# Two-layer diffusion transformer on one core: which chunks of the mLSTM projection are computed ahead of the layer norm, and where gates and modulation rows stand behind it

### What is the reference?

```python
# end of layer 0
x = _layer_norm(ALPHA * x + ml[5] * ffn(...), ln_g[0, 1], ln_b[0, 1])
# start of layer 1, its modulation from c
ml = jnp.split(silu(c) @ mod_w[1] + mod_b[1], 6)
h = x * (1.0 + ml[1]) + ml[0]
qk, v, og, g = split(h @ w_in)           # 1024 | 1024 | 1024 | 32 columns
qk = silu(centred_conv(qk, conv_w, conv_b))   # width 3 along the tokens
q, k = split(qk)                         # 512 columns each: 4 chunks of 128
...                                      # g: gate rows, log-sigmoid, running sums and maxima
y = mlstm(q, k, v, g)
x = _layer_norm(ALPHA * x + ml[2] * (sigmoid(og) * head_norm(y)) @ w_out, ...)
```

### What does the change do?

It takes query chunk 2, too, from the un-normalised residual, as a pass of its own behind the sums of the norm; sets the norm's sums behind six of the eight steps of chunks 0 and 1 instead of three; takes all mean subtractions of this norm to DVE (two of eight were POOL's), and the three `late_query` calls in between its multiplications; runs the gate product step by step with query chunk 3 lagging three steps; loads the first two key chunks' weights ahead of modulation 3 and puts that modulation's rows behind key chunk 5. ACT zeroes the gate weights (POOL did) and prepares them ahead of the norm.

```diff
-    N_FX, N_Q, MOD_PRE = 4, 2, 3
-    FX_ORDER, LN_AFTER = (2, 3, 0, 1), 3
+    N_FX, N_Q, MOD_PRE = 4, 3, 3
+    FX_ORDER, LN_AFTER = (2, 3, 0, 1), 6
...
-    LAG = 2
+    LAG = 3
...
-    SUB_DVE, LEAD = KD - 2, 3
+    SUBS, LEAD = (KD - 2, KD, KD - 2), 3
...            # SyncE
-        sp.wait_ge(prod, BASE[1][0]["prod"])
-        for k in range(MOD_PRE):
-            sp.dma_start(mod_pre[:, k, :], ...).then_inc(mod_pre_in, 16)
         for i, f in enumerate(FX_ORDER):
             ...
+        sp.wait_ge(prod, BASE[1][0]["prod"])
+        for k in range(MOD_PRE):
+            sp.dma_start(mod_pre[:, k, :], ...).then_inc(mod_pre_in, 16)
         mod_units(1, 2, MOD_PRE)
-        mod_units(1, 3)
         for i in range(N_FX, N_IN1):
-            n = NB["in1"] + i
+            n = unit_at("in1", i)
+            if i == N_FX + 2:
+                mod_units(1, 3)
...            # TensorE
+        def q_part(f, k):
+            for w, z, st, sp_ in ((0, zqhi, k == 0, False), (0, zqlo, False, False), (1, zqhi, False, k == KD - 1)):
+                for a, b, at in Q_MM:
+                    mm = pe.matmul(q_bank(f)[:, at:at + b - a], fx_chunk(f, w, k), z[:, k, a:b], start=st, stop=sp_)
+            return mm
...
         for k in range(KD):
             if k == LN_AFTER:
                 ln_sums(1)
             pe.wait_ge(zq_lo, k + 1)
-            for f in range(N_Q):
...
+            for f in range(2):
+                mm = q_part(f, k)
...
-        pe.wait_ge(ln_mean, 2)
-        pe.wait_ge(ln_var, 2)
         pe.wait_ge(mod_pre_in, 16 * MOD_PRE)
         ...
-        mod_rows_stacked(1, 2, rows2, MOD_PRE, KD - 1)
+        pe.wait_ge(ln_mean, 2)
+        for k in range(KD):
+            mm = q_part(2, k)
+        mm.then_inc(ffn_tile, 1)
+        mod_rows_stacked(1, 2, rows2, MOD_PRE, KD)
...
-        rest = [(1, 2, rows2, KD - 1)] + [(1, 3, rows3, k) for k in range(KD)]
+        pe.wait_ge(gate_lo, 1)
+        pe.wait_ge(ln_var, 2)
         for k in range(KD + LAG):
             if k < KD:
                 pe.wait_ge(input_lo, 2 * KD + k + 1)
-            for f, kf in ((2, k), (3, k - LAG)):
-                ... mm = m_chunk(f, kf)
-            if k < len(rest):
-                l, g, rows, n = rest[k]
-                mod_rows_stacked(l, g, rows, n, n + 1)
-        pe.wait_ge(gate_lo, 1)
-        pe.wait_ge(late_q, 2)
-        for k in range(KD):
-            mm = project(PS[1], wg[:, 0, k, :], wg[:, 1, k, :], hT1[:, k, :], hlo1[:, k, :], k == 0, k == KD - 1, ALL_SEGS)
-        mm.then_inc(gate_mm, 1)
-        mod_columns(1, 2, rows2)
+                mm = project(PS[3], wg[:, 0, k, :], wg[:, 1, k, :], hT1[:, k, :], hlo1[:, k, :], k == 0, k == KD - 1, ALL_SEGS)
+                if k == KD - 1:
+                    mm.then_inc(gate_mm, 1)
+            if k >= LAG:
+                if k == LAG:
+                    pe.wait_ge(late_q, 1)
+                mm = m_chunk(3, k - LAG)
+        mm.then_inc(ffn_tile, 1)
         for f in range(4, 8):
+            if f == 4:
+                pe.wait_ge(late_q, 3)
             ...
             for k in range(KD):
                 mm = m_chunk(f, k)
+                if f == 4 and k == 4:
+                    mod_columns(1, 2, rows2)
+                if f == 6 and k == 5:
+                    mod_columns(1, 3, rows3)
             mm.then_inc(unit_done, 1)
+            if f == 5:
+                mod_rows_stacked(1, 3, rows3)
...            # ScalarE: splits of the last two query weights one step earlier, gate weights ahead of the norm
-                        if l == 0 and m in (3, 5):
+                        if l == 0 and m in (2, 4):
                             fx_split(2 + m // 4)
...
             if l == 0:
+                gate_weights()
                 layer_norm(1)
...            # VectorE
             if l == 0:
                 square_sum(1, KD - 1)
+                zq_low(KD - 2)
                 zq_low(KD - 1)
-                layer_norm(1, lambda k: low_chunk(2, k, hT1, hlo1, hlo1_raw))
                 dve.wait_ge(gate_hi, 1)
                 ...                         # low parts of the gate weights
-                for f in range(N_Q):
-                    late_query(f)
-                mod_rows_stacked(1, 2, PS[2][:, T:])
+                layer_norm(1, lambda k: low_chunk(2, k, hT1, hlo1, hlo1_raw), between=lambda k: late_query(k // 2 - 1) if k in (2, 4, 6) else None, lag=1)
+                mod_rows_stacked(1, 2, PS[1][:, T:])
...            # GpSimd
-                        pool.memset(wg[:, :, :, :].bitcast(F32), 0.0).then_inc(gate_zero, 1)
...
-            if l == 0:
-                pool.wait_ge(zq_lo, KD)
-                layer_norm(1)
```

More of the change, by code:

```diff
@@ L161, in build @@
     onec = sb("onec", [P, 1])
-    qc = again[:, 56:60].rearrange("p (f n) -> p f n", f=2)
-    gb = again[:, 60:61]
+    qc = again[:, 56:62].rearrange("p (f n) -> p f n", f=3)
+    gb = again[:, 62:63]
     _, qsB = under(("qsB_pad", [P, 2 * T], F32), ("qsB", [P, 2, T], F32R))
@@ L372, in fx_w @@
     def fx_w(f, part):
-        if f < N_Q:
-            return w_unit(w_place(f + 2), part)
-        return fx0_w[:, part] if f == N_Q else (fx1_hi, fx1_lo)[part][:, :, :]
+        if f < 2:
+            return w_unit(w_place(f), part)
+        return fx0_w[:, part] if f == 2 else (fx1_hi, fx1_lo)[part][:, :, :]
     def fx_chunk(f, part, k):
@@ L479, in build @@
         BASE.append(base)
-    N_FX, N_Q, MOD_PRE = 4, 2, 3
-    FX_ORDER, LN_AFTER = (2, 3, 0, 1), 3
+    N_FX, N_Q, MOD_PRE = 4, 3, 3
+    FX_ORDER, LN_AFTER = (2, 3, 0, 1), 6
     STAGES = (("mod00", KD), ("mod01", KD), ("in0", N_IN0), ("mod03", KD), ("mod04", KD), ("mod02", KD), ("mod10", KD),
-              ("mod11", KD), ("mod05", KD), ("mod14", KD), ("mod15", KD), ("out0", N_OUT), ("ffn0", N_FFN + N_FX), ("mod12", KD - MOD_PRE), ("mod13", KD), ("in1", N_IN1 - N_FX),
+              ("mod11", KD), ("mod05", KD), ("mod14", KD), ("mod15", KD), ("out0", N_OUT), ("ffn0", N_FFN + N_FX), ("mod12", KD - MOD_PRE), ("in1", 2), ("mod13", KD), ("in1_rest", N_IN1 - N_FX - 2),
               ("out1", N_OUT), ("ffn1", N_FFN))
@@ L511, in build, with unit_at, done_at @@
         table["in1"] -= N_FX
+    def unit_at(stage, i):
+        return NB[stage] + i + (KD if stage == "in1" and i >= N_FX + 2 else 0)
+    def done_at(stage, i):
+        return UB[stage] + i + 1 + (KD if stage == "in1" and i >= N_FX + 2 else 0)
     MOD_AT = {}
@@ L531, in q_bank, with late_row @@
     def q_bank(f):
-        return PS[(0, 1, 2, 3, 0, 2, 3, 0)[f]]
+        return PS[(0, 1, 2, 0, 2, 1, 3, 0)[f]]
+    def late_row(f):
+        return li[:, f, 0:LAT] if f < 2 else mq[:, f, :]
     def q_made(f):
@@ L770, in slot_waits @@
         for f in range(N_FX):
-            if f < N_Q:
-                waits["fx", f, 0] = latest(last[2 * w_place(f + 2) + b] for b in range(2))
-            elif f == N_Q:
+            if f < 2:
+                waits["fx", f, 0] = latest(last[2 * w_place(f) + b] for b in range(2))
+            elif f == 2:
                 waits["fx", f, 0] = ((prod, BASE[1][0]["prod"]),)
@@ L913, in _ @@
         ffn_units(0)
-        sp.wait_ge(prod, BASE[1][0]["prod"])
-        for k in range(MOD_PRE):
-            sp.dma_start(mod_pre[:, k, :], mod_w[1, k * P:(k + 1) * P, 2 * D:3 * D]).then_inc(mod_pre_in, 16)
         w_in = m_w_in[0].rearrange("(k p) n -> p k n", p=P)
@@ L921, in _ @@
             unit(n, view(n % RING, KD), w_in[:, :, f * P:(f + 1) * P])
+        sp.wait_ge(prod, BASE[1][0]["prod"])
+        for k in range(MOD_PRE):
+            sp.dma_start(mod_pre[:, k, :], mod_w[1, k * P:(k + 1) * P, 2 * D:3 * D]).then_inc(mod_pre_in, 16)
         mod_units(1, 2, MOD_PRE)
-        mod_units(1, 3)
         for i in range(N_FX, N_IN1):
-            n = NB["in1"] + i
+            n = unit_at("in1", i)
+            if i == N_FX + 2:
+                mod_units(1, 3)
             slot_free(n)
@@ L1454, in _ @@
             pe.wait_ge(zq_lo, k + 1)
-            for f in range(N_Q):
-                for w, z, st, sp_ in ((0, zqhi, k == 0, False), (0, zqlo, False, False), (1, zqhi, False, k == KD - 1)):
-                    for a, b, at in Q_MM:
-                        mm = pe.matmul(q_bank(f)[:, at:at + b - a], fx_chunk(f, w, k), z[:, k, a:b], start=st, stop=sp_)
+            for f in range(2):
+                mm = q_part(f, k)
                 if k == KD - 1:
                     mm.then_inc(ffn_tile, 1)
-        rows2, rows3 = PS[2][:, T:], PS[3][:, T:]
-        pe.wait_ge(ln_mean, 2)
-        pe.wait_ge(ln_var, 2)
+        rows2, rows3 = PS[1][:, T:], PS[0][:, T:]
         pe.wait_ge(mod_pre_in, 16 * MOD_PRE)
@@ L1480, in _ @@
                 pe.wait_ge(input_lo, 2 * KD + k + 1)
-            for f, kf in ((2, k), (3, k - LAG)):
[L1482 to L1487, removed]
-            if k < len(rest):
-                l, g, rows, n = rest[k]
-                mod_rows_stacked(l, g, rows, n, n + 1)
-        pe.wait_ge(gate_lo, 1)
-        pe.wait_ge(late_q, 2)
```

(100 more changed lines are left out.)

### What does the profiler show before the change?

One profiled execution on the slowest core, in us unless ns is written; L12 is line 12 of the kernel. 1 busy time (PEld: TensorE's weight loads), 2 busy tenths in 40 slices (PEclk: granted clock), 3 DMA queues, 4 the chain that ended last, 5 costly groups with the idle time before them and its releaser, 6 DMA issues. The chain is left out here.

```text
span 1804.5 us, 25317 instructions
## 1 busy us (share of the span) xinstructions
PE 1709.8 (95%) x10068; PEld 1436.5 (80%) x10068; DVE 998.3 (55%) x1622; ACT 746.3 (41%) x1151; POOL 855.4 (47%) x491
## 2 busy tenths in 40 slices
PE   4999999999899999999999997999978999999997
PEld 2888767755487889999999995877767879889886
DVE  2133345666567866464646679850287885333354
ACT  1531323655434853232323346452435583333344
POOL 1342212166536366464544651342335757566475
PEclk8999999999999999999999999999989999999999
DMA  9312242265412121212122243322201323333231
GB/s 349 89 47 59 59 140 94 94 185 172 135 47 71 47 70 59 82 56 84 49 78 63 71 132 127 101 59 70 59 1 47 94 70 118 94 94 115 72 117 59
DMA packets 189515, 163.81 MB, mean 91 GB/s; under 512 B 17742, under 2 KB 168494, under 8 KB 189398
## 3 DMA queue, kind: packets, MB, share of 16 engines
q1 hardware_dynamic: 187616, 160.92, 29.3%
q10 hardware_dynamic: 1782, 1.28, 0.2%
HBM read 160.08 MB, written 2.10 MB: 90 GB/s over the span
## 5 line engine op out<-in xcount | busy, mean ns | idle before, releaser
L3214 POOL TENSOR_TENSOR wsplit<-wsplit_raw,wsplit 128x512 fp32r<-128x512 f32 x108 | 149.8, 1407 | 118.4 <-DVE wsplit_raw L2753 105.6
L2584 DVE SCALAR_TENSOR_TENSOR xT<-ps,modc,xT 128x512 f32<-128x512 f32 (+1 forms) x168 | 104.1, 657 | 150.0 <-PE ps L1036 128.0
L1036 PE MATMUL ps<-us_a,wsplit 128*128 128x512 f32 x864 | 179.9, 355 | 3.1 <-DVE us_a L2854 1.7
L3199 POOL TENSOR_TENSOR wsplit<-ring,wsplit 128x1024 fp32r<-128x1024 f32 (+1 forms) x48 | 112.3, 2353 | 112.3 <-ACT wsplit L1918 112.3
L1036 PEld LDWEIGHTS ps<-us_a,wsplit 128*128 128x128 f32 x864 | 142.2, 188 | 27.8 <-DVE us_a L2854 2.4
L1036 PE MATMUL ps<-h,wsplit 128*128 128x512 f32 x720 | 156.0, 377 | 1.0 <-DVE hu L2677 1.0
L1930 ACT ACTIVATE wsplit<-wsplit_raw 128x512 fp32r<-128x512 f32 x108 | 68.4, 633 | 204.0 <-DVE wsplit_raw L2753 204.0
L1036 PE MATMUL ps<-us_b,wsplit 128*128 128x512 f32 x720 | 151.1, 354 | 1.7 <-DVE us_b L2854 1.7
L1036 PEld LDWEIGHTS ps<-h,wsplit 128*128 128x128 f32 x720 | 127.8, 188 | 26.1 <-DVE hu L2677 1.2
L3214 POOL TENSOR_TENSOR wsplit<-ring,wsplit 128x512 fp32r<-128x512 f32 x81 | 115.4, 1436 | 61.0 <-ACT wsplit L1930 61.0
L1036 PEld LDWEIGHTS ps<-us_b,wsplit 128*128 128x128 f32 x720 | 118.4, 188 | 21.5 <-DVE us_b L2854 2.1
(11 more groups left out here) (495 smaller groups left out, 3959.8 us busy)
## 6 DMA issues: line engine op xcount, KB each, us to landing
ring<-in_ffn_w_in SPq DMA_DIRECT2D x88, 512.0 KB, 3.8
ring<-in_mod_w SPq DMA_DIRECT2D x77, 512.0 KB, 4.5
ring<-in_ffn_w_out SPq DMA_DIRECT2D x40, 512.0 KB, 3.4
ring<-in_m_w_in SPq DMA_DIRECT2D x24, 512.0 KB, 3.7
ring<-in_ab_w_in SPq DMA_DIRECT2D x21, 512.0 KB, 3.9
mod_rest<-in_mod_w SPq DMA_DIRECT2D x10, 512.0 KB, 15.8
ring<-in_ab_w_out SPq DMA_DIRECT2D x8, 512.0 KB, 4.3
ring<-in_m_w_out SPq DMA_DIRECT2D x8, 512.0 KB, 4.0
```

The costliest lines, as they stand in the source:

```text
L1036: mm = pe.matmul(dst[:, a:b], w, h[:, a:b], start=st, stop=sp_)
L2584: ins = dve.scalar_tensor_tensor(xT[:, m, a:b], pair[:, a:b], modc[:, l, g, m, v:v + 1], xT[:, m, a:b], ALU.mult, ALU.add)
L3199: pool.tensor_tensor(down_unit(l, g, q, 1), down_ring(l, g, q), down_unit(l, g, q, 0).bitcast(F32), ALU.subtract).then_inc(lo_made, 1)
L3214: pool.tensor_tensor(w_op(l, p, o, 1), src, w_op(l, p, o, 0).bitcast(F32), ALU.subtract).then_inc(s_lo, 1)
```

### What were the times without the change?

| | |
|---|---|
| median of 3 runs | 1812.77 us |
| lowest, highest | 1802.86, 9325.23 us |
| the profiled execution's own time | 1806.19 us |
| its span in the trace | 1804.5 us |
| mean granted TensorE clock | 0.985 |
| busy: PE, DVE, POOL, ACT | 1709.8, 998.3, 855.4, 746.3 us |

### What was expected?

The prediction took DVE to set the pace where the change acts, with PE waiting. Key chunk 4 starting 4.6 us earlier cancels 4.9 us for modulation 3's units: 1805 us against the profiled 1806, range 1797 to 1814.

### What happened to the run time?

New time over old: 1.0053, so slower.

The changed kernel is slower: 1818.26 us median of 6 runs (1815.13 to 1820.34), against 1810.68 us of the kernel before on the same chip. One of the 6 executions of the kernel before took 9325 us and is in no ratio; the other five have a median of 1808.59 us. Against these the ratio is 1.0053, 95% interval [1.0037, 1.0069], about 9.6 us: within 2%, as forecast, but outside the range of 1797 to 1814. The profiled execution has a span of 1817.1 us at a mean granted clock of 0.978; before it was 1804.5 us at 0.985.

What follows compares the result with a forecast made beforehand.

Steps and rivals of the forecast that it cites:

- The holes around the norm are filled by a third query chunk: Around the norm, in two windows where PE is busy 1.84 and 1.61 of 4 us, query chunk 2 fills the holes.
- The norm's first multiplication stays at about the same time, since faster subtractions pay for ACT's gate weights: The norm's start on DVE: about 1108.2 us; subtractions shrink from 4.34 us toward 3 x 0.95, ACT's delay offsets it.
- DVE then needs 25.4 us and ends at 1133.6; key chunk 4 starts at 1137.4: DVE's norm stage: 21 operations, 20 us, plus late queries, 5.4 us; PE then needs 3.8 us, chunk 4 wins 4.6 us.
- The eight units come back behind key chunk 5 at 0.61 us each, 4.9 us: Behind key chunk 5: modulation 3's eight units, until now hidden in chunks 2 and 3, cost 4.9 us, cancelling 4.6 won.
- DVE's convolutions pace as before behind that: Behind key chunk 5, DVE's convolutions and gate scans pace as before, starting at most a microsecond or two earlier.
- The strongest way to a slower time is the norm's chain, with a falling clock: Late queries and modulation 2 stall the norm chain, PE waits another 10 us, clock drops, convolutions slip: 1845 us, chance 0.02.

### Why was the prediction wrong?

The main cause of the 9.6 us is that the eight weight units of modulation 3 were put in one burst behind key chunk 5. The weights stream through a ring of four slots. Four units were there, the other four were loaded while PE waited for them (4.7 us), and key chunk 6's weights, next in the ring, were loaded and split after them (4.85 us more). The whole took 14.7 us instead of the 4.9 us of the units' own work, and the first nine products of chunk 6 ran at half clock, 0.64 instead of 0.35 us, 2.6 us more. Put on the kernel before, this part alone cost as much as the whole change (ratio 1.0063); with this part wholly put back, its loads, its units and DVE's copy of its rows, and all else as changed, the kernel took 0.9987 of before. The sum nearly closes: from the FFN's end to the first transpose of the gate rows the changed kernel takes 10.5 us more. 14.7 and 2.6 us are the burst and the half clock, 3.8 us go off since key chunk 4 starts that much earlier by this count, and 3.1 us are waits behind chunk 4's start that only the kernel before has (2.2 and 0.9 us): 10.4 us.

Step by step:

- *The holes around the norm are filled by a third query chunk.* Right for the first (the 4 us from 1096): PE is busy 4.00 of 4 us where it was 1.84. The second (from 1112) stays, 1.98 against 1.61.
- *The norm's first multiplication stays at about the same time, since faster subtractions pay for ACT's gate weights.* Too careful: three subtractions began 2.8 us earlier (1101.1 against 1103.9), took 2.69 us without POOL beside them instead of 4.34, and the multiplication came at 1104.3 instead of 1108.2. The Trainium skill, GPSIMD Engine Reference, section 1 (Specifications), says that GpSimd's way to SBUF is shared with VectorE and that VectorE instructions with two SBUF inputs contend for it; these durations agree. The gain was lost at once: the first high part of the normalised input waited 2.97 us on ACT until the third query chunk was made (1109.4), a wait that the prediction did not count.
- *DVE then needs 25.4 us and ends at 1133.6; key chunk 4 starts at 1137.4.* The end came out right, 1133.3, by luck: DVE began 3.9 us earlier than the sum and took 29.0 us, 3.6 more. It stood 2.65 us for that first high part, and its last two low parts took 4.01 us instead of 1.9. From there PE needed 6.4 us to chunk 4, not 3.8, and started it at 1139.7: it still had half of the step before to do, and from 1134 to 1136 it ran at a granted clock of 0.50.
- *The eight units come back behind key chunk 5 at 0.61 us each, 4.9 us.* This is the step that failed. 0.61 us is the price of a unit that lies in SBUF. Before the change the units were used one every 2.1 us, and PE waited 0.5 us for a load in all; in the burst the price is the ring's: use, free, load, land, and then the same again for the weights queued behind. The eight units and the wait behind them held PE for 14.7 us, three times the forecast term. The prediction took a duration from a place where loads were hidden to a place where they weren't.
- *DVE's convolutions pace as before behind that.* The prediction saw no wait there, but the change had made one: DVE's copy of modulation 3's rows now stands behind a convolution in its program. In the changed kernel it doesn't show, since PE comes too late to notice. With the burst spread over chunks 4 and 5, PE waited 4.7 us for it and the ratio was still 1.0019; with the units back among the gate steps but the copy left late, it waited 8.9 us, ratio 1.004. That is why the parts don't add up: 1.0063 for the move alone and 1.004 for the rest with the late copy, 1.0053 together.
- *The strongest way to a slower time is the norm's chain, with a falling clock.* The clock did fall there: its mean was 0.67 from 1118 to 1124 us and 0.81 from 1130 to 1136, with stretches at 0.50. But with modulation 3 wholly put back, and the norm's stage as changed, the kernel took 0.9987 [0.9974, 1.0] of before, though PE then waited 5.2 us at the last gate step. That stage was not the loss.

With both waits taken away, the units spread and the copy early, the kernel took 1801.33 us, 0.9961 [0.9945, 0.9976] of before. Of the 5.1 us by which its trace is shorter, the stretch of the change gives 1.3; the rest lies behind it, where the granted clock was higher, and isn't shown to be the change's. So the other parts cost nothing and won little; the loss came of the place of one.

Half a clock behind a wait: in the burst of the changed kernel PE waited 2.77, 0.66 and 0.94 us for units 5, 6 and 7; units 5 and 6 still took 0.61 us, units 7 and 8 took 1.04 and 1.03, and from 1166 us the granted clock read 0.50, 1.2 GHz. It was back when PE had worked 5.9 us without a wait (from 1172.1 to 1178.0). The Trainium skill, TensorE: Matmul & The Clock Gate, Part 1 (What's actually happening), names the two levels 1.2 and 2.4 GHz and an idle PE as the reason for the lower; this trace agrees.

### What carries over to other kernels?

Work that streams weights has two prices, one with its loads hidden and one without; before moving it, count how many of its units the buffer holds and what queues behind them in the same buffer. Spread a burst over work whose loads have landed, rather than putting it ahead of work whose loads queue behind it. After removing the wait that shows, look for the next one in the other engines' program order: a late copy is invisible as long as its reader is later.

### What did the runs show of the hardware?

A load of 512 KB of modulation weights landed 4.8 us after its issue (median between 1105 and 1175 us; 5.4 us in the burst, 1150 to 1175), eight times the 0.61 us in which PE uses it. The loads of units 5 to 8 were issued within 1.76 us from 1158.06, and still PE got them 1.3 to 1.6 us apart (1162.06, 1163.33, 1164.89, 1166.23), with the DMA engines busy at a share of 0.95 and moving 344 GB/s. So this spacing is the queue's pace, not the latency of one load: 512 KB in the mean 1.39 us is, by estimate, 377 GB/s.

DVE's instructions took a multiple of their time beside POOL's weight splits. In the kernel before, the same scan took 0.68 and 2.73 us:

```profile
1163.41 0.68 DVE L2963 TENSOR_TENSOR_SCAN gt<-li 8x256 f32<-8x256 f32 x1
1165.43 2.73 DVE L2963 TENSOR_TENSOR_SCAN gt<-li 8x256 f32<-8x256 f32 x1
```

```profile
1164.32 3.30 POOL L3168 TENSOR_TENSOR wlo<-ring,whi 128x1024 fp32r<-128x1024 f32 x1 [3.93 <-ACT whi L1695]
```

Between 1120 and 1340 us of that trace seven DVE instructions that read only SBUF began during such a split, and each ended 0.3 to 0.8 us behind the split's end, whatever its size. Those that read PSUM were not held up: DVE's copy of modulation 2's rows took 1.71 us beside a split in the changed kernel (1133.18) and without one before (1130.80). In the changed kernel the norm's last two low parts, the first begun during a split, took 4.01 us together instead of 1.9.
